# Page numbers read into registers one stage early, and the fourth batch's keys loaded into query columns during prompt attention

### Which function is being tuned?

```python
ki_past = cache_kidx[layer, page_table].reshape(DB, past, IDX_DIM)
sc = indexer_scores(qi, wi, concatenate([ki_past, ki_new]))
_, idx = lax.top_k(sc, topk)                       # 129 of 516 keys
k_sel = where(in_past, cache_k[layer, phys, off], k_new[b_ix, nidx])
v_sel = where(in_past, cache_v[layer, phys, off], v_new[b_ix, nidx])
logits = einsum('bthd,btkhd->bthk', q, k_sel) * HEAD_DIM ** -0.5 + bias
p = softmax(where(valid, logits, -inf))
out = einsum('bthk,btkhd->bthd', p, v_sel)         # 8 heads of 64
...
x = x + (sigmoid(g_ssm) * (y_ssm @ w_ssm_out) + sigmoid(g_attn) * (y_attn @ w_attn_out)) @ w_o
x = x + square(relu(rms_norm(x) @ w_up)) @ w_down
```

### What does the change do?

SyncE reads all 32 page numbers into registers during the block of prompt attention. Once the logits of the first four rows of query tiles are done (`qk_done` at 32), the keys of batch 3 are loaded into `qT[:, :, 0:512]`, whose queries are not used again. In the sample attention block the keys of batch 7 are loaded ahead of the values of batches 4 and 5, and the values of batches 6 and 7 no longer wait for the first product with values. Some page buffers get other places.

```diff
--- before.py
+++ after.py
@@ -1674,8 +1674,10 @@
     inv_b = [view(o, H, HD) for o in (25240, 25752)]
     inv_T = [view(o, 4, P) for o in (26264, 26776)]
 
-    Kp = [view(o, NPG, AW) for o in (19096, 6424, 14872, 21144, 27544, 39832, 19096, 21144)]
-    Vp = [view(o, NPG, AW) for o in (23192, 8472, 16920, 25240, 29592, 41880, 23192, 25240)]
+    Kp = [view(19096, NPG, AW), view(6424, NPG, AW), view(14872, NPG, AW), qT[:, :, 0:AW], view(27544, NPG, AW),
+          view(21144, NPG, AW), view(19096, NPG, AW), qT[:, :, 0:AW]]
+    Vp = [view(23192, NPG, AW), view(8472, NPG, AW), view(16920, NPG, AW), view(25240, NPG, AW), view(29592, NPG, AW),
+          qT[:, :, AW:2 * AW], view(21144, NPG, AW), view(27544, NPG, AW)]
     Qbd = view(48280, NB, 4, H * NS)
     TbS = view(49304, P + NS)
     eselb = view(49436, P).bitcast(BF16).rearrange("p (b h t) -> p b h t", h=H, t=NS)
@@ -1744,19 +1746,19 @@
     def load_new_v(sp, b):
         sp.dma_start(vnew[b % 5][0:NS, :], nv[1][NS * b:NS * (b + 1), :]).then_inc(v_in[b], 16)
 
+    page_ids = {}
+
+    def read_pages(sp, b):
+        for j in range(NPG):
+            page_ids[b, j] = page_of(sp, b, j)
+
     def load_keys(sp, b):
         for j in range(NPG):
-            load_page(sp, Kp[b][:, j, :], "cache_k", page_of(sp, b, j), k_in[b])
+            load_page(sp, Kp[b][:, j, :], "cache_k", page_ids[b, j], k_in[b])
 
     def load_values(sp, b):
         for j in range(NPG):
-            load_page(sp, Vp[b][:, j, :], "cache_v", page_of(sp, b, j), v_in[b])
-
-    def load_pages(sp, b):
-        for j in range(NPG):
-            page = page_of(sp, b, j)
-            load_page(sp, Kp[b][:, j, :], "cache_k", page, k_in[b])
-            load_page(sp, Vp[b][:, j, :], "cache_v", page, v_in[b])
+            load_page(sp, Vp[b][:, j, :], "cache_v", page_ids[b, j], v_in[b])
 
     def row_bank(u, hh):
 
@@ -1797,7 +1799,13 @@
             for b in range(2):
                 load_new_v(sp, b)
             for b in range(3):
-                load_pages(sp, b)
+                read_pages(sp, b)
+                load_keys(sp, b)
+                load_values(sp, b)
+            for b in range(3, NB):
+                read_pages(sp, b)
+            sp.wait_ge(qk_done, 2 * U_WIDE)
+            load_keys(sp, 3)
             sp.wait_ge(rest_in, 16 * (4 * H + 1))
 
         @block.gpsimd
@@ -2127,21 +2135,23 @@
         def _(sp):
             load_new_v(sp, 2)
             load_new_v(sp, 3)
-            load_pages(sp, 3)
             load_keys(sp, 4)
+            load_values(sp, 3)
             load_keys(sp, 5)
             sp.wait_ge(kT_done, 4)
             load_keys(sp, 6)
+            sp.wait_ge(kT_done, 16)
+            load_keys(sp, 7)
             load_new_v(sp, 4)
             load_values(sp, 4)
             load_values(sp, 5)
-            sp.wait_ge(kT_done, 16)
-            load_keys(sp, 7)
+            sp.wait_ge(kT_done, 4 * 5)
+            load_values(sp, 7)
+            sp.wait_ge(kT_done, 4 * 6)
+            load_values(sp, 6)
             sp.wait_ge(pv_done, 1)
             for b in range(5, NB):
                 load_new_v(sp, b)
-            for b in range(6, NB):
-                load_values(sp, b)
             load_wb(sp, 0)
 
         @block.tensor
```

### Where does the old version spend its time?

One profiled execution on the slowest core, in us unless ns is written; L12 is line 12 of the kernel. 1 busy time (PEld: TensorE's weight loads), 2 busy tenths in 40 slices (PEclk: granted clock), 3 DMA queues, 4 the chain that ended last, 5 costly groups with the idle time before them and its releaser, 6 DMA issues.

```text
span 1755.0 us, 31434 instructions
## 1 busy us (share of the span) xinstructions
PE 1646.0 (94%) x12368; PEld 1510.6 (86%) x12368; DVE 1149.8 (66%) x1946; ACT 738.5 (42%) x1333; POOL 641.3 (37%) x382
## 2 busy tenths in 40 slices
PE   6999879999999998997899999899999999999998
PEld 6997559999999955554699999899999899999998
DVE  5684666998875528872343169565555578998786
ACT  6423547547334435453322335444444433333342
POOL 6121116312212000001544330444444476777792
PEclk9999989999999989999899999999999989999999
DMA  6322151224961114006552433564444464453422
GB/s 164 107 80 59 41 67 53 94 90 119 155 170 40 42 53 146 1 1 201 187 163 90 135 90 107 178 190 166 141 141 145 168 234 160 164 168 135 136 88 99
DMA packets 170197, 209.11 MB, mean 119 GB/s; under 512 B 27410, under 2 KB 114418, under 8 KB 170002
## 3 DMA queue, kind: packets, MB, share of 16 engines
q1 hardware_dynamic: 170050, 207.10, 39.3%
HBM read 148.28 MB, written 58.78 MB: 118 GB/s over the span
## 4 chain that ended last, share of the span: by engine, by line
PE 30%; POOL 9%; DVE 4%; DMA 3%; issue 2%; ACT 2%; SPq 1%; DVEq 0%; ACTq 0%; POOLq 0%
PE psum L139 10%; PE psum L141 10%; PE psum L140 10%; POOL da_lo L3262 5%; DMA view_at<-hid_dram 3%; POOL view_at L3271 1%; ACT da_hi L3138 1%; POOL view_at L3278 1%; POOL view_at L3281 1%; POOL view_at L3274 1%; DVE view_at L3342 1%; SPq L2724 1%; DVE b_lo L3348 1%; PE psum L2863 0%; ACT db_hi L3133 0%
## 5 line engine op out<-in xcount | busy, mean ns | idle before, releaser
L139 PE MATMUL psum<-db_hi,da_hi 128*128 128x264 f32 x896 | 256.6, 286 | 13.9 <-DVE view_at L3458 8.1
L139 PE MATMUL psum<-b_hi,ua_hi 128*128 128x264 f32 x896 | 257.0, 287 | 9.9 <-DVE psum L3406 3.4
L140 PE MATMUL psum<-db_lo,da_hi 128*128 128x264 f32 x896 | 256.4, 286 | 0.0
L141 PE MATMUL psum<-db_hi,da_lo 128*128 128x264 f32 x896 | 256.4, 286 | 0.0
L141 PE MATMUL psum<-b_hi,ua_lo 128*128 128x264 f32 x896 | 256.0, 286 | 0.0
L140 PE MATMUL psum<-b_lo,ua_hi 128*128 128x264 f32 x896 | 255.4, 285 | 0.0
L3258 POOL TENSOR_TENSOR ua_lo<-view_at,ua_hi 128x512 fp32r<-128x512 f32 x99 | 137.3, 1391 | 189.2 <-ACT ua_hi L3067 189.1
L211 POOL TENSOR_TENSOR w_lo<-view_at,w_hi 128x2048 fp32r<-128x2048 f32 (+1 forms) x18 | 81.9, 4548 | 323.7 <-ACT w_hi L205 323.6
L139 PE MATMUL psum<-h_hi,w_hi 128*128 128x352 f32 x600 | 195.1, 325 | 1.3 <-POOL w_lo L211 1.3
L140 PE MATMUL psum<-h_lo,w_hi 128*128 128x352 f32 x600 | 192.7, 321 | 0.0
L141 PE MATMUL psum<-h_hi,w_lo 128*128 128x352 f32 x600 | 192.6, 321 | 0.0
(11 more groups left out here) (398 smaller groups left out, 3978.2 us busy)
## 6 DMA issues: line engine op xcount, KB each, us to landing
hid_dram<-view_at SPq DMA_DIRECT2D x112, 264.0 KB, 2.1
view_at<-hid_dram SPq DMA_DIRECT2D x56, 528.0 KB, 3.8
view_at<-w_in SPq DMA_DIRECT2D x18, 1024.0 KB, 5.4
view_at<-w_up SPq DMA_DIRECT2D x16, 1024.0 KB, 6.3
view_at<-w_down SPq DMA_DIRECT2D x32, 512.0 KB, 5.7
gate_dram<-view_at SPq DMA_DIRECT2D x48, 176.0 KB, 2.0
view_at<-gate_dram SPq DMA_DIRECT2D x16, 528.0 KB, 4.5
view_at<-cache_k SPq DMA_DIRECT2D x32, 256.0 KB, 3.5
```

Source lines behind the costliest of these rows:

```text
L139: nc.tensor.matmul(out, lhs[0], rhs[0], start=start, stop=False, skip_group_check=more)
L140: nc.tensor.matmul(out, lhs[0], rhs[1], start=False, stop=False, skip_group_check=more)
L141: return nc.tensor.matmul(out, lhs[1], rhs[0], start=False, stop=stop, skip_group_check=more)
```

### How fast was the old version?

| what | us |
|---|---|
| median of 3 runs | 1759.78 |
| the 3 runs | 1758.2 to 1760.35 |
| the profiled execution's own time | 1756.8 |
| span of its profile | 1755.0 |
| PE busy (share of the span) | 1646.0 (94%) |
| DVE busy | 1149.8 (66%) |
| ACT busy | 738.5 (42%) |
| POOL busy | 641.3 (37%) |

### What was predicted before the run?

No engine was taken as full in sample attention: TensorE's chain set the end, then GpSimd's queue. Waits of 1.28 + 4.06 = 5.3 us go, GpSimd limits the gain to 5 us, giving 1754.8 us, range 1752.0 to 1758.0.

### Did it help?

New time over old: 0.9962, so close to no change.

The changed kernel takes 1748.64 us (median of 8 runs, 1744.41 to 1753.49), the kernel before 1755.04 us (median of 8, 1752.14 to 1760.35). The ratio is 0.9962, with a 95% interval of 0.9945 to 0.9979: about 6.7 us faster, between 3.7 and 9.7.

A forecast was written before the change was run, and what follows sets the result against it.

The forecast's parts named there:

- both waits of TensorE for keys go: Sample attention block: TensorE's waits for keys of batch 3 (1.28 us) and batch 7 (4.06 us) both vanish, 5.3 us.
- a little of the second wait comes back behind ScalarE's copies of `ys_raw`: Sample attention block: ScalarE's `ys_raw` copies, queued ahead of batch 7's keys, return a little of the 4.06 us; no size.
- a little more is won when the output weights no longer hold ScalarE: Sample attention block: output weights, issued sooner, stop holding ScalarE ahead of the second group's probabilities; a little gained.
- GpSimd then sets the end, about 22.3 us after its first subtraction: Sample attention block: GpSimd starts subtracting 1.28 us sooner, at 827.5, runs its queue for 22.3 us, ends at 849.7.
- The block's gain of 5 us: Sample attention block ends near 850.0, where the next began at 855.01: 5 us less, and everything behind moves up equally.
- The way to end slower: Sample attention block: lower TensorE clock over second group's logits and transposes, or late values, uses up the gain; about 1764 us.

### Why was the prediction right in its direction and wrong in its time?

**The main cause.** SyncE's queue in the sample attention block was too long by its own issue time: 36 reads of page numbers at 0.57 to 0.64 us each, some 21 to 23 us in a block of 60.6 (an estimate from the times at which pages were issued with and without a read). What stood late in that queue, the keys of batch 7 and then the output weights, came late. With the reads moved ahead and nothing else changed the block fell from 60.61 to 54.84 us, as in the changed kernel (54.79), and the time to 0.9969 of before (0.9954 to 0.9983). Loading batch 3's keys in prompt attention and issuing batch 7's earlier each bring nothing when alone: 60.55 and 61.69 us. Both together, with the later values moved too but without the early reads, reach 57.87 us. On top of the early reads they add 0.05 us, which single traces cannot tell from nothing.

**That both waits of TensorE for keys go** (1.28 us for batch 3, 4.06 us for batch 7): right; no wait for keys is left in the trace after. But the prediction explained the second wait by the pages of values queued ahead of batch 7's keys and gave the early reads no part in either. That attribution failed. With batch 3's keys early alone the other wait grew to 4.90 us; with the order alone the wait of 4.06 us went and TensorE stood 5.47 us instead for probabilities that ScalarE copies behind the split of the output weights, whose transfer it awaited for 4.70 us.

**That a little of the second wait comes back behind ScalarE's copies of `ys_raw`**: right, and short by half. In batch 7's transposes TensorE now stands 1.07 us for ScalarE and 1.01 us for VectorE, which the prediction did not have. From batch 6's first transpose to the instruction behind batch 7's last it took 7.7 us in place of 10.4, so 2.7 of the 4.06 us were won there. VectorE was late by one short copy, which took 2.05 us beside GpSimd's first subtraction in place of 0.17.

**That a little more is won when the output weights no longer hold ScalarE**: the size was wrong for the reason above. ScalarE's wait for them was only 1.33 us in the kernel before because the late keys hid the rest; once the keys are on time and the reads are not, it is the next limit of the block. With the new order and buffers but each page number again read just before its transfer, issuing the weights earlier took the block from 57.87 to 54.80 us.

**That GpSimd then sets the end, about 22.3 us after its first subtraction**: the sum held. It took 845.83 - 823.69 = 22.1 us. In the three kernels with a block of 54.8 us (the changed one, the one with the early reads alone, and the one that reads late but issues the weights earlier) GpSimd starts 32.3 us into it, ends 54.4 to 54.5 us into it, and the next block begins 0.35 us later. In each of them, though, VectorE's last subtraction at the end of TensorE's chain is done within 0.15 us of GpSimd, so these traces do not part the two limits; no run lightened one of them alone.

**The block's gain of 5 us**: measured 5.8. The term that was too small is the start of GpSimd's first subtraction, taken to move by the 1.28 us of the first wait alone. It moved by 2.06 us (34.35 to 32.29 us into the block). Only 0.94 us of that were there when batch 5's transposes began. The rest came during these: in the kernel before the 16 of them, at 815.53, ran while a clock of 0.53 was granted, close to the lower of TensorE's two levels (1.2 of 2.4 GHz), and took 3.74 us; in the changed kernel the same 16 took 2.61 us, from 811.59 to 814.20, waits between them included, at 1.00.

**The predicted time of 1754.8 us, with a range of 1752.0 to 1758.0**: the measured 1748.64 lies outside, 6.2 us below the forecast. The failed step is the level that the gain was taken from. It was 1759.78 us, the median of three runs of the kernel before; over eight runs that kernel's median is 1755.04, and the lowest of the first three (1758.2) lies above each of the other five (1752.14 to 1755.78). That is 4.7 us of the miss, and the size of the gain, 6.4 us between the medians in place of 5.0, is about 1.4. In two later series the kernel before had medians of 1757.23 us (31 runs, 1751.36 to 1765.4) and 1755.22 us (13 runs). What moves the level is open. A range of 6 us around one level left no room for the level itself.

**The way to end slower**, with the lower clock falling on the second group: part of it happened and was cancelled. In the trace after, the second group's logits took 5.90 us in place of 3.91, at a granted clock of 0.66, but its product with values took 3.64 in place of 5.79, at 1.00 in place of 0.62. Over the whole block the granted clock rose from 0.86 to 0.94. The transfers were no trouble: all pages were issued 25 us into the block.

### What carries over to other kernels?

Count what a queueing engine does besides issuing: a register read ahead of each transfer can cost more than issuing it (here 0.57 to 0.64 us against about 0.48 us), and it delays everything behind it, not only the transfer it serves. If the waits at one late transfer are removed by reordering, ask at once which transfer is now last in that queue and who needs it; here the same lateness came out again at the weights. A small wait behind a large one can grow when the large one goes and the queue is no faster (here from 1.33 us to 4.70 or 2.69), and vanish when the queue is (with the reads moved ahead).

### What did the runs show of the hardware that was not expected?

- Once the reads are gone, the transfers themselves fill the DMA engines. Stretches of the changed kernel and of the kernel before (busy time by engine, then the granted clock, the DMA engines' busy share and GB/s):

```profile
807.60:811.60 4.00, 2.23 (x25) 1.76 (x18) 2.05 (x5) 1.87 (x4) 0.00 (x0) 1.00 0.99 359
811.60:814.10 2.50, 2.28 (x17) 1.77 (x18) 1.14 (x3) 1.10 (x2) 0.00 (x0) 1.00 1.02 379
```

```profile
811.50:815.50 4.00, 2.26 (x31) 1.77 (x21) 2.00 (x5) 1.86 (x4) 0.00 (x0) 1.00 0.77 241
815.50:819.10 3.60, 3.57 (x16) 3.05 (x17) 1.18 (x3) 1.19 (x2) 0.00 (x0) 0.53 0.69 200
```

  In the same part of the block the pages went at 359 to 379 GB/s instead of 200 to 241. Even so, neither in the changed kernel nor with the reads ahead alone did TensorE wait over 0.36 us for keys or values.

- A short wait may cost TensorE's clock later. In the two kernels where TensorE waited 1.28 and 1.62 us for batch 3's keys (the kernel before, and the new order alone), the 16 transposes of batch 5 ran at a granted clock of 0.53 and took 3.74 us. In the five where that wait was at most 0.36 us they ran in two pieces of 1.10 and 1.30 us. No run changed that wait alone, so its part is not shown to be the cause. The Trainium skill, page "TensorE: Matmul & The Clock Gate", section "What's actually happening", says that the default state is throttled and that activity releases the throttle. The trace agrees as far as it goes: in the kernel before, the stretch at 0.53 follows waits of 1.28, 0.55 and 1.43 us; in the changed kernel, where the clock stayed at 1.00, the waits of 0.56 and 1.43 us are there too and the 1.28 is not.

- A short VectorE copy can be held for as long as a GpSimd instruction runs. Timelines of VectorE in the changed kernel and in the kernel before:

```profile
824.09 2.05 DVE L2246 COPY view_at<-view_at 128x16 f32<-128x16 f32 x1 [0.75 <-PE psum L2168]
```

```profile
833.75 0.17 DVE L2236 COPY view_at<-view_at 128x16 f32<-128x16 f32 x1 [5.34 <-PE psum L2158]
```

  In the changed kernel the copy ended at 826.14. GpSimd's four subtractions from 823.69 on take 9.59 us, 2.4 each, so the first ended at 826.1. In the five kernels where this copy fell into that subtraction it took 2.04 to 2.05 us, in the two where GpSimd stood idle 0.17. It is not so for every VectorE instruction: a reciprocal beside a later subtraction took 0.16 us in both kernels. No run moved GpSimd's work alone.

- The lower clock wandered without changing the block's length. With the reads ahead alone the second group's product with values took 5.34 us and its logits 4.63; with the weights earlier it was 3.64 and 5.99; both blocks took 54.8 us.
